# Where the products of the input projection stand among the steps of a linear attention

### What is the reference?

```python
h = rms_norm(x, lw['norm1_gain']) * (1 + scale1) + shift1
u_pool, q_na, k_na, v_na, q_la, k_la, v_la, g_la, lr_f, lr_b = jnp.split(h @ lw['w_in'], IN_SPLIT_POINTS, axis=-1)
...
def step(S, inp):                     # gla_chunk_scan, forward and backward
    qc, kc, vc, gc = inp
    b = jnp.cumsum(gc, axis=2)
    o_inter = jnp.einsum('bhtd,bhde->bhte', qc * jnp.exp(b), S)
    decay = jnp.exp(jnp.where(mask, b[:, :, :, None, :] - b[:, :, None, :, :], -jnp.inf))
    attn = jnp.einsum('bhtd,bhsd,bhtsd->bhts', qc, kc, decay)
    o_intra = jnp.einsum('bhts,bhse->bhte', attn, vc)
    b_last = b[:, :, -1:, :]
    S = jnp.exp(b_last[:, :, 0, :])[..., None] * S + jnp.einsum('bhsd,bhse->bhde', kc * jnp.exp(b_last - b), vc)
    return S, o_inter + o_intra
```

### What was edited?

The number of products done by the start of a step is raised for steps 4 to 9. Per step from 3 to 9 there were 14, 15, 14, 14, 15, 14 and 15 products; now there are 30, 47, 23, 0, 0, 0 and 1. The tiles end after 48, 96 and 144 products, so step 4 now reads the third tile, whose low part GpSimd makes. GpSimd's copies of the queries of pair 1 by head wait for the scores of pair 0, which stand behind those products; they are moved behind the making of that low part.

```diff
+AHEAD = {4: 16, 5: 48, 6: 57, 7: 43, 8: 28, 9: 14}
+
+
 def product_at(step):
 
     if step <= HEAD_STEPS * PAIRS:
-        return step * 3 * MMS // HEAD_STEPS
+        return step * 3 * MMS // HEAD_STEPS + AHEAD.get(step, 0)
     return min(3 * PAIRS * MMS + (step - HEAD_STEPS * PAIRS) * 4 * MMS // TAIL_STEPS, (3 * PAIRS + 4) * MMS)
...
                     if t == T_PAIR + 1:
                         q_by_head(0)
                         states_by_head(0)
+                    if t == T_PAIR + 2:
                         q_by_head(1)
-                    if t == T_PAIR + 2:
                         for j in range(1, NP):
                             if j + 1 < NP:
                                 q_by_head(j + 1)
```

### Where does the old version spend its time?

One profiled execution on the slowest core, in us unless ns is written; L12 is line 12 of the kernel. 1 busy time (PEld: TensorE's weight loads), 2 busy tenths in 40 slices (PEclk: granted clock), 3 DMA queues, 4 the chain that ended last, 5 costly groups with the idle time before them and its releaser, 6 DMA issues.

```text
span 1781.3 us, 27593 instructions
## 1 busy us (share of the span) xinstructions
PE 1637.7 (92%) x11384; PEld 1573.6 (88%) x11384; DVE 1097.7 (62%) x1886; ACT 539.2 (30%) x890; POOL 623.2 (35%) x295
## 2 busy tenths in 40 slices
PE   3798888889999999999988799898999999999997
PEld 3687777779999999999988788787999999999997
DVE  7887687866788588757737856667644313431341
ACT  2232244343222122212333224544332212221232
POOL 3135211116343334343462441121533333333335
PEclk9897899999999999999998789999999999999999
DMA  9410133312343444344231102221222222222212
GB/s 362 149 61 15 59 112 115 114 36 95 107 154 130 166 142 148 137 142 155 82 103 57 40 24 66 66 70 47 72 72 72 71 75 80 71 72 75 80 60 95
DMA packets 54508, 171.44 MB, mean 96 GB/s; under 512 B 6832, under 2 KB 15728, under 8 KB 54000
## 3 DMA queue, kind: packets, MB, share of 16 engines
q1 hardware_dynamic: 54384, 169.68, 28.7%
HBM read 165.86 MB, written 3.80 MB: 95 GB/s over the span
## 4 chain that ended last, share of the span: by engine, by line
PE 78%; DVE 15%; issue 2%; DMA 2%; ACT 2%; POOL 0%; SPq 0%; DVEq 0%; ACTq 0%
PE acc L1305 55%; PE acc L1288 13%; PE acc L1325 2%; PE banks_OX L1477 2%; PE banks_OX L1515 1%; DVE banks_OX L786 1%; DVE weights L1138 1%; DMA w_ada<-in_w_gate 1%; DVE means L836 1%; DVE kk L812 1%; PE bank_S L1460 1%; PE bank_S L1414 1%; PE banks_OX L1444 1%; DVE mod_w L812 1%; DVE means L834 1%
## 5 line engine op out<-in xcount | busy, mean ns | idle before, releaser
L513 POOL TENSOR_TENSOR w_lo<-w_raw,w_hi 128x1024 fp32r<-128x1024 f32 (+1 forms) x196 | 506.2, 2584 | 1046.2 <-ACT w_hi L591 1046.1
L591 ACT ACTIVATE w_hi<-w_raw 128x1024 fp32r<-128x1024 f32 (+1 forms) x196 | 205.4, 1049 | 659.0 <-PE acc L1305 458.8
L1305 PE MATMUL acc<-h_hi,w_hi 128*128 128x320 f32 (+1 forms) x1440 | 331.4, 311 | 0.5 <-DVE means L1238 0.5
L1305 PE MATMUL acc<-h_lo,w_hi 128*128 128x320 f32 (+1 forms) x1440 | 331.4, 311 | 0.0
L1305 PEld LDWEIGHTS acc<-h_hi,w_hi 128*128 128x128 f32 x1440 | 243.2, 189 | 2.5 <-issue 0.9
L1305 PEld LDWEIGHTS acc<-h_lo,w_hi 128*128 128x128 f32 x1440 | 242.8, 189 | 0.0
L1305 PE MATMUL acc<-h_hi,w_lo 128*128 128x320 f32 (+1 forms) x1440 | 231.1, 313 | 0.0
L1305 PEld LDWEIGHTS acc<-h_hi,w_lo 128*128 128x128 f32 x1440 | 220.1, 190 | 0.0
L1198 DVE SCALAR_TENSOR_TENSOR x<-acc,mods,x 128x320 f32<-128x320 f32 (+2 forms) x192 | 72.6, 434 | 213.7 <-PE acc L1305 201.5
L1305 PE MATMUL acc<-y_lo,w_hi 128*128 128x320 f32 x808 | 184.0, 309 | 0.0
L1305 PE MATMUL acc<-y_hi,w_hi 128*128 128x320 f32 x808 | 183.9, 309 | 0.0
(11 more groups left out here) (248 smaller groups left out, 2194.1 us busy)
## 6 DMA issues: line engine op xcount, KB each, us to landing
w_raw<-in_w SPq DMA_DIRECT2D x176, 512.0 KB, 3.6
mod_w<-in_w_ada SPq DMA_DIRECT2D x72, 512.0 KB, 3.6
bias<-in_bias SPq DMA_DIRECT2D x48, 192.0 KB, 2.6
w_ada<-in_w_ada SPq DMA_DIRECT2D x16, 512.0 KB, 10.0
w_raw<-in_w SPq DMA_DIRECT2D x16, 384.0 KB, 3.1
w_ada<-in_w_gate SPq DMA_DIRECT2D x8, 512.0 KB, 8.7
x<-in_x SPq DMA_DIRECT2D x1, 2560.0 KB, 10.0
out_x<-x SPq DMA_DIRECT2D x1, 2560.0 KB, 7.5
```

What stands on the lines that cost most here:

```text
L513: pool.tensor_tensor(w_lo[p][:, 0:n], raw[p][:, 0:n], w_hi[p][:, 0:n].bitcast(F32), ALU.subtract).then_inc(lo_made[p], 1)
L591: act.activation(w_hi[p][:, 0:n], raw[p][:, 0:n], ACT.Copy).then_inc(hi_made[p], 1)
L1305: mm = pe.matmul(acc[p][:, half, 0:rows.shape[1]], w[:, k * P:(k + 1) * P], rows, start=w is w_hi[p] and k == 0 and m is hi, stop=w is w_l ...
```

### What were the times without the change?

| | |
|---|---|
| time, median of 3 runs | 1785.93 us (1784.6 to 1788.76) |
| profiled execution: time, span | 1783.07 us, 1781.3 us |
| TensorE matmuls, busy | 1637.7 us, 92% of the span |
| VectorE, busy | 1097.7 us, 62% |
| GpSimd, busy | 623.2 us, 35% |
| ScalarE, busy | 539.2 us, 30% |
| mean granted TensorE clock | 0.962 |
| share of the chain that ended last: TensorE, VectorE | 78%, 15% |

### Faster or slower?

Slower: a run takes 0.99% more time than it did.

| | before | after |
|---|---|---|
| time, median of 4 runs | 1786.94 us (1784.6 to 1788.76) | 1804.29 us (1801.97 to 1804.56) |
| ratio to before, 95% interval | | 1.0099 (1.0087 to 1.0111) |
| span of the profiled execution | 1781.3 us | 1800.2 us |

What follows compares the result with a forecast made beforehand. Matrix products are bound by TensorE, 92% busy, except in the linear attention, where it waits. Per layer 7 us lost up to step 5 and 4 us won in steps 6 to 8: net 6 us lost in two, 1792 us, range 1780 to 1807.

Steps and rivals of the forecast that it cites:

- The direction and the place: Step 4, linear attention: products of the next weight tile, low part made until 1012.27, run ahead of the first scores; slower 0.53.
- The loss up to step 5: Linear attention, steps 4 and 5: step 5 ends near 1029 instead of 1021.9, 7 us lost per layer.
- Steps 6 to 8: Emptied of products, held by VectorE at some 7 us a step: 21 us instead of 24.8, 4 us won.
- Step 9: Linear attention, step 9: stays bound by the norm on VectorE; no size given.
- The way to the other side: Fewer gaps in step 3 keep the clock high: 3 us back, scan 1 to 2 us earlier, near 1780 us; faster 0.22.
- The price of the products: 57 products from steps 6 to 9, 0.15 or 0.27 us each: 8 to 12 us per layer if they hide.
- The sum: Both layers: net 3 us lost per layer, 6 us in two, giving 1792 us.

### Why was the prediction right, and where it was off?

The main cause of the slower time (1804.29 against 1786.94 us) is that products of a weight tile that was not split yet were put ahead of the first scores of the linear attention. TensorE stood for 10.55 us in the first layer and 9.78 us in the second until GpSimd had made that tile's low part, and everything of the linear attention stood behind it. With the same products, but the tile split by ScalarE and GpSimd ahead of the work that had delayed the split, the kernel took 1777.75 us, 26.5 us less, and less than before the change. The second cause is TensorE's clock in the steps that the change emptied: with 14 throwaway products in each of steps 6 to 8, and the wait left in, it took 1791.57 us, 12.7 us less than without them. The two effects are larger than the loss, since the products pulled forward also won time; how they add when both are cured was not tried. With only those products pulled forward whose tiles are split by then, and the others spread over steps 6 to 9, it took 1781.06 us; with only GpSimd's copies moved behind the low part, and the products as before, 1788.55 us. (The kernel before took 1785.70 us beside these runs.)

- **The direction and the place.** The prediction said that step 4 would run into a tile whose low part comes too late, since ScalarE makes the high part only behind its exponential. That is what the trace shows: exponential at 1016.14, high part at 1017.10, low part at 1018.22, products at 1020.92, after a wait of 9.78 us.
- **The loss up to step 5.** Forecast 7 us a layer, measured 5.1 and 5.9 us. The term was a little large, mostly because it had all 24 products after the wait at the low clock, 6.4 us; they took 5.1 us in the first layer and 5.6 in the second (1020.92 to 1026.51), since the clock rose on the way.
- **Steps 6 to 8: the step that failed.** The prediction took 21 us for them, from the work of VectorE, and so a gain of 4 us a layer. They took 28.4 and 29.2 us, a loss of 3.6 and 4.4. It put nothing in for TensorE's clock. Emptied, TensorE had a granted clock of 0.65 and 0.60. Scores and outputs of a step cost 8.4 us (1047.91 to 1056.31, step 7 of the second layer) in place of 4.9 (1034.69 to 1039.56 in the kernel before), more than the 7 us that the prediction gave VectorE for a whole step. With the throwaway products the clock was 0.93 and 1.00 and the steps took 24.0 and 22.5 us, nearer to the forecast. The same steps also ran slow, 30.2 and 26.7 us at 0.55 and 0.63, where the tile was split early, so the wait in step 4 isn't needed for it. A smaller part was VectorE's own: beside GpSimd's copies its arguments of the keys took 3.94 us in step 6 in place of 2.25, 1.7 us a layer. With the tile split early they took 1.42 us there, and the steps were slow all the same.
- **Step 9.** Forecast unchanged, held by a norm on VectorE; measured 13.05 us after 13.07.
- **The way to the other side.** The prediction named as its strongest rival that a fuller step 3 keeps the clock up through the products for the states. It did: in the first layer they took 2.1 us (128.47 to 130.54) in place of 3.9 (127.96 to 131.88, with an idle gap of 0.68 us in it). But 16 more products stand ahead of them, 2.4 us, and in the second layer VectorE's scan, which adds up the states, began 8.79 us after the transposes in place of 8.91, only 0.1 us earlier and not 1 to 2.
- **The price of the products.** At its two prices, 0.15 and 0.27 us, the 57 products are worth 8.6 to 15.4 us a layer and not 8 to 12. The sum does not use this.
- **The sum.** Forecast 6 us in both layers, 1792 us; measured 17.4 us, 1804.29 us. The profiled executions differ by 18.9 us, 13 more than forecast: steps 6 to 8 make up 2 x 4 + 3.6 + 4.4 = 16 us, and the smaller loss up to step 5 gave 3 us back. The direction came from a term that was right; that the time still fell inside the range of 1780 to 1807 us, near its upper end, is in part luck, since no term of the prediction stood for those upper 15 us.

On the clock, the Trainium skill ("TensorE: Matmul & The Clock Gate", Part 1: The HAM clock gate) says that the low clock is the default and that activity lifts it, between the two levels 1.2 and 2.4 GHz. The runs agree: more products in the same steps raised the granted clock from 0.60 to 1.00. For the prediction that rule would have meant asking what clock TensorE keeps in steps that lose their products.

### What carries over to other kernels?

Before work is pulled forward into a wait, ask for each piece when its operands are ready and who makes them. Products of a tile whose split stands behind the very chain that TensorE waits for do not fill a wait, they lengthen it. Move the producer first: here, with the same products and the tile split earlier, the kernel took 8 us less than before the change, and with only the ready products pulled forward 5 us less. And look at what is left where the work came from: with their products steps 6 to 8 took 24.8 us at a granted clock of 0.90, and without them 28.4 and 29.2 us at 0.65 and 0.60.

### What did the runs show of the hardware that was not expected?

- The changed kernel was faster with more for TensorE to do: 84 throwaway products took 12.7 us off it (1804.29 to 1791.57 us). Without them TensorE waited up to 2 us at a time in the emptied steps (1.98 us in step 6, 1.08 us in step 8 of the second layer) and the granted clock of steps 6 to 8 was 0.60; the kernel before, without a wait in these steps, had 0.90, and with the throwaway products it was 1.00.
- VectorE's multiplication of the keys by head took 4.21 us in the kernel before, while GpSimd was copying queries and then making a low part (until 1012.27), and 1.43 us in the changed kernel, where GpSimd began the low part at 1018.22, near its end. The timeline row of VectorE in the kernel before, second layer:

```profile
1008.68 4.21 DVE L982 TENSOR_TENSOR kk<-kk,kr 128x256 f32<-128x256 f32 x4 [1.12 <-ACT kk L671]
```

in the changed kernel:

```profile
1017.23 1.43 DVE L985 TENSOR_TENSOR kk<-kk,kr 128x256 f32<-128x256 f32 x4 [1.12 <-ACT kk L674]
```

and in the kernel before with only GpSimd's copies of the queries moved behind the low part, which then began at 1011.21:

```profile
1010.22 1.43 DVE L982 TENSOR_TENSOR kk<-kk,kr 128x256 f32<-128x256 f32 x4 [1.12 <-ACT kk L671]
```

The Trainium skill ("SBUF — State Buffer", Who interferes with whom) says that a VectorE instruction with two inputs in SBUF contends with a GpSimd instruction that reads SBUF. These rows agree, at nearly three times the duration. Part of the wait of 6.15 us that the change wanted to fill came from this: with the copies moved, the first operation of the mask ended 7.0 us after the start of the first scores (1005.24 to 1012.25) in place of 9.8 (1003.70 to 1013.50). The kernel did not gain from it (1788.55 us), because the second scores then waited for the copies.
